# Spreading a reload over sixteen steps and moving a block of table work up by one round, in an eight-core encoder layer

## The edit

The output product's steps load x in sixteen pieces of one 512-column tile each (256 KB), one every fourth step from step 8 to step 68, instead of in two transfers of 2 MB at step 14; the wait of the residual counts all eight pieces of its half. All work on the tables of group `j` (VectorE's, TensorE's and SyncE's) stands one round earlier. The last group's convolution copy thereby comes in round 21 instead of at step 10, and the store of the last table at step 4, a second one beside that of round 21, is gone.

```diff
@@ residual @@
                 if i == 1:
-                    dve.wait_ge(x_back[b], 16)
+                    dve.wait_ge(x_back[b], 16 * DT)
@@ block.sync @@
                 for j in range(4):
+                    if h == 10 + 3 * j:
+                        sp_store_outputs(sp, j)
                     if h == 11 + 3 * j:
-                        sp_store_outputs(sp, j)
+                        sp_store_table(sp, j)
                     if h == 12 + 3 * j:
-                        sp_store_table(sp, j)
-                    if h == 13 + 3 * j:
                         sp_convolution(sp, j)
             for t in range(STEPS):
                 load_half(sp, 2 * t + 8)
                 load_half(sp, 2 * t + 9)
                 if t < NB:
                     store_hidden(sp, HT - 1, t)
-                if t == 4:
-                    sp_store_table(sp, 3)
-                if t == 10:
-                    sp_convolution(sp, 3)
-                if t == 14:
-                    sp.wait_ge(tables_stored, 48 * 4)
-                    for b in range(NB):
-                        sp.dma_start(xres[b], a["x"][b]).then_inc(x_back[b], 16)
+                if t >= 8 and t % 4 == 0 and t < 72:
+                    b, m = divmod(t // 4 - 2, DT)
+                    if t == 8:
+                        sp.wait_ge(tables_stored, 48 * 4)
+                    sp.dma_start(xres[b][:, m, :], a["x"][b, :, m, :]).then_inc(x_back[b], 16)
@@ block.vector @@
             for j in range(4):
-                early[9 + 3 * j] = lambda j=j: prep_inputs(dve, st, j)
-                late[9 + 3 * j] = lambda j=j: prep_outputs(dve, st, j, 0)
-                early[10 + 3 * j] = lambda j=j: prep_outputs(dve, st, j, 1)
-                early[11 + 3 * j] = lambda j=j: prep_taps(dve, st, j)
-                late[11 + 3 * j] = lambda j=j: prep_table(dve, st, j)
+                early[8 + 3 * j] = lambda j=j: prep_inputs(dve, st, j)
+                late[8 + 3 * j] = lambda j=j: prep_outputs(dve, st, j, 0)
+                early[9 + 3 * j] = lambda j=j: prep_outputs(dve, st, j, 1)
+                early[10 + 3 * j] = lambda j=j: prep_taps(dve, st, j)
+                late[10 + 3 * j] = lambda j=j: prep_table(dve, st, j)
@@ block.tensor @@
             for h in range(PLAIN, HT):
-                if h >= 11 and (h - 11) % 3 == 0:
-                    pe_tables(pe, (h - 11) // 3)
+                if h >= 10 and (h - 10) % 3 == 0:
+                    pe_tables(pe, (h - 10) // 3)
                 pe_round(pe, h)
```

## The program it belongs to

```python
def encoder_layer(x, h0_re, h0_im, hist, pos0, p):
    h = x + 0.5 * rms_norm(swiglu(rms_norm(x, p["ffn1_pre_g"]), p["ffn1_w_in"], p["ffn1_w_out"]), p["ffn1_post_g"])
    z = rms_norm(h, p["mix_pre_g"])
    proj = z @ p["w_in"] + p["b_in"]
    ...
    y_ssm, s_re, s_im = s5_branch(u_ssm, h0_re, h0_im, p["ssm_lambda_re"], p["ssm_lambda_im"], p["ssm_log_step"],
                                  p["ssm_b_re"], p["ssm_b_im"], p["ssm_c_re"], p["ssm_c_im"], p["ssm_d"],
                                  p["ssm_w_glu"], p["ssm_b_glu"])
    ...
    merged = g_ssm * y_ssm + g_pool * y_pool
    h = h + rms_norm(merged @ p["w_out"], p["mix_post_g"])
    h = h + 0.5 * rms_norm(swiglu(rms_norm(h, p["ffn2_pre_g"]), p["ffn2_w_in"], p["ffn2_w_out"]), p["ffn2_post_g"])
```

## Where the time went without the edit

| what | value |
|---|---|
| median time (lowest) | 1043.64 us (1042.92 us) |
| time of the profiled execution | 1044.0 us |
| its span on the slowest core (core 4) | 1042.2 us |
| spans of the eight cores | 1020.4 to 1042.2 us |
| TensorE matmul busy | 990.6 us, 95% |
| VectorE busy | 605.8 us, 58% |
| ScalarE busy | 353.3 us, 34% |
| GpSimd busy | 100.9 us, 10% |
| DMA traffic | 170.84 MB, mean 164 GB/s |
| chain of work that ended last | PE 81%, DMA 8%, DVE 6% |

### Profiler output for the unedited kernel

The page is one execution under the profiler, slowest core; times in us unless marked ns, Lnnn a source line. Parts: engine busy times, 40 slices in busy tenths (PEclk is TensorE's granted clock), DMA queues, the critical chain, the costliest instruction groups (busy, mean ns, idle before and its releaser), DMA issues.

```text
span 1042.2 us, 14293 instructions; the slowest of 8 cores (1020.4 to 1042.2 us)
## 1 busy us (share of the span) xinstructions
PE 990.6 (95%) x5372; PEld 859.1 (82%) x5372; DVE 605.8 (58%) x1127; ACT 353.3 (34%) x657; POOL 100.9 (10%) x213
## 2 busy tenths in 40 slices
PE   7999999999999999998979999999995997899997
PEld 7888888888888888876858888888884997899997
DVE  1796668876877869653446468965652953222202
ACT  3553333333233333333444455554340011210000
POOL 0000006800000000000001022310425000000000
PEclk7899999999999999999989999999998898899999
DMA  9211323224343535358997766673189848878880
GB/s 271 70 62 51 105 81 102 61 82 120 107 110 92 148 102 155 93 141 193 251 295 199 193 183 178 173 212 113 46 290 238 298 116 242 288 240 285 280 269 22
DMA packets 79605, 170.84 MB, mean 164 GB/s; under 512 B 13104, under 2 KB 27056, under 8 KB 78768
## 3 DMA queue, kind: packets, MB, share of 16 engines
q1 hardware_dynamic: 77808, 167.54, 55.8%
q10 hardware_dynamic: 1728, 2.38, 0.6%
HBM read 147.38 MB, written 24.61 MB: 165 GB/s over the span
## 4 chain that ended last, share of the span: by engine, by line
PE 81%; DMA 8%; DVE 6%; SPq 1%; ACT 1%; issue 1%; POOL 1%; DVEq 0%; POOLq 0%; ACTq 0%
PE bank L400 19%; PE bank L402 19%; PE bank L401 19%; PE bank L1511 8%; DMA raw_reg_sb<-w_out 6%; PE bank L1537 4%; PE bank L1122 3%; PE bank L1421 2%; PE bank L1452 1%; DMA ring_own_sb<-w_own 1%; DVE ring_parts_sb L343 1%; PE bank L430 1%; PE bank L1237 1%; PE bank L1307 1%; PE bank L1304 1%
## 5 line engine op out<-in xcount | busy, mean ns | idle before, releaser
L343 DVE TENSOR_TENSOR ring_parts_sb<-raw_reg_sb,ring_parts_sb 128x512 fp32r<-128x512 f32 x310 | 214.8, 721 | 178.9 <-ACT ring_parts_sb L338 178.0
L400 PE MATMUL bank<-big_parts_sb,ring_parts_sb 128*128 128x512 f32 x692 | 272.2, 393 | 3.1 <-DVE big_parts_sb L514 2.3
L402 PE MATMUL bank<-big_parts_sb,ring_parts_sb 128*128 128x512 f32 x692 | 270.9, 391 | 0.0
L401 PE MATMUL bank<-big_parts_sb,ring_parts_sb 128*128 128x512 f32 x692 | 270.7, 391 | 0.0
L338 ACT ACTIVATE ring_parts_sb<-raw_reg_sb 128x512 fp32r<-128x512 f32 x310 | 180.8, 624 | 117.6 <-PE bank L402 73.8
L400 PEld LDWEIGHTS bank<-big_parts_sb,ring_parts_sb 128*128 128x128 f32 x692 | 130.9, 189 | 31.4 <-issue 3.4
L402 PEld LDWEIGHTS bank<-big_parts_sb,ring_parts_sb 128*128 128x128 f32 x692 | 130.7, 189 | 27.5
L401 PEld LDWEIGHTS bank<-big_parts_sb,ring_parts_sb 128*128 128x128 f32 x692 | 130.8, 189 | 26.8
L400 PE MATMUL bank<-ring_parts_sb 128*128 128x512 f32 x352 | 139.5, 396 | 12.2 <-DVE ring_parts_sb L343 12.2
L401 PE MATMUL bank<-ring_parts_sb 128*128 128x512 f32 x352 | 138.6, 394 | 0.0
L402 PE MATMUL bank<-ring_parts_sb 128*128 128x512 f32 x352 | 138.3, 393 | 0.0
(11 more groups left out here) (258 smaller groups left out, 1051.1 us busy)
## 6 DMA issues: line engine op xcount, KB each, us to landing
big_own_sb<-w_own SPq DMA_DIRECT2D x68, 512.0 KB, 6.0
raw_reg_sb<-w_gv SPq DMA_DIRECT2D x44, 512.0 KB, 4.4
raw_reg_sb<-w_out SPq DMA_DIRECT2D x88, 256.0 KB, 4.1
raw_reg_sb<-hid_dram SPq DMA_DIRECT2D x88, 256.0 KB, 3.8
ring_own_sb<-w_own SPq DMA_DIRECT2D x35, 512.0 KB, 5.6
tables_dram<-x_reg_sb SPq DMA_DIRECT2D x14, 512.0 KB, 8.1
hid_dram<-ta_sb SPq DMA_DIRECT2D x22, 256.0 KB, 5.1
hid_dram<-tb_sb SPq DMA_DIRECT2D x22, 256.0 KB, 4.8
```

The costliest lines, as they stand in the source:

```text
L343: tt(w_lo[i], src, w_hi[i].bitcast(F32), ALU.subtract).then_inc(w_ready, 1)
L400: nc.tensor.matmul(out, ll, rh_, start=first, stop=False, skip_group_check=again)
L401: nc.tensor.matmul(out, lh, rh_, start=False, stop=False, skip_group_check=again)
L402: return nc.tensor.matmul(out, lh, rl, start=False, stop=last, skip_group_check=again)
```

## Forecast, written ahead of the run

TensorE was taken to bound the kernel almost everywhere, at full clock, starving twice where the change acts. The sum was 1043.6 - 16.2 (both gaps) - 0.7 (before step 0) + 3 (round 8) = 1029.7 us; predicted 1030 us, range 1024 to 1037.

## On the chip

The kernel now needs 1.2% less time.

The changed kernel takes 1030.85 us (median of 4 runs, 1029.01 to 1031.59) against 1043.64 us for the kernel before (1042.92 in another run): 12.8 us less. The ratio is 0.9882, with a 95% interval of 0.9862 to 0.9902, so it is faster by 1.2%, which is clear of the scatter but small.

A forecast was written before the change was run, and what follows sets the result against it.

The forecast's parts named there:

- Both gaps close: Output product's steps, 482 to 500 and 516 to 540 us: TensorE's two starved stretches both go, 16 us less.
- What makes the second gap: Output product's steps, 516 to 540 us: TensorE loses 9.4 us because halves queue behind 4 MB of x in one go.
- Round 8: Moved first table work: VectorE waits for GpSimd until 209.2 us, frees a bank near 213.5 us, costing TensorE about 3 us.
- 0.7 us before step 0: Before the output product's first step: about 0.7 us comes back, as the last table work no longer delays VectorE.
- The other side: Output product's steps and round 8: pieces of x still starve TensorE 1 us each, round 8 loses 6 us; 1048 us.

## Review

### Why the time was right, and which steps to it were not

**The time.** I gave 1030 us (1024 to 1037); 1030.85 us was measured, and the ratio 0.9882 (0.9862 to 0.9902) stands beside the 0.987 of the forecast. Part of that agreement is luck: as the last but one paragraph of this section shows, the steps that I summed brought 3.2 us less than I gave them on the slowest cores, and scatter of 4.3 us behind them made up for it.

**The main cause.** The gain comes from TensorE no longer starving in the first quarter of the output product's 88 steps. Each step uses loads of 256 KB (halves) that SyncE issues up to eight ahead, and TensorE waits when VectorE cannot yet make the low part of one that has not landed. These waits were 4.4 to 13.0 us by core in the kernel before and are none on any core in the changed one. The table transfers that the change takes out of the steps are enough for nearly all of it: with the table work moved and x still in one burst of 4 MB, the ratio was 0.9894 (0.9863 to 0.9925), and the changed kernel's beside it 0.9892 (0.9863 to 0.9921). With x in pieces and the table work left where it was, the ratio was 0.9913 (0.9890 to 0.9935). Either part alone brings most of the gain, and the two do not add up.

**Both gaps close: right.** I read 16.2 us of lost matmuls on core 4, the slowest, in two gaps, one behind the second store of the last table and one behind the load of x, and forecast that both go. From 482 to 500 us TensorE now does 81 matmuls for 50, from 516 to 540 us 107 for 65, at a granted clock of 1.00.

**What makes the second gap: wrong.** I put its 9.4 us down to "the 4 MB of x in one go". That step failed. With the table work moved and x left in one go, TensorE waited 0 to 1.4 us behind x, where the kernel before had 4.4 to 7.8 us. With only the second store left out, 1.4 to 4.2 us remained. So the burst costs TensorE little unless it meets a stock of halves that is already run down. The store (1.15 MB) is part of what runs it down: leaving it out alone took 9.4 us off the longest span of four cores (1054.7 to 1045.3 us), over both gaps. That the convolution copy is the rest is argued and not shown, as no kernel moved it alone: its eight issues hold SyncE's queue for 6.25 us just ahead of x, and the eight halves behind them are issued back to back. Spreading x is enough to close its own gap too (with the pieces alone 0.3 us was left behind x on one core and nothing on the others, while 2.8 to 5.7 us stayed behind the second store on the same chip), but it adds nothing measurable to the table work: 0.9894 and 0.9892. I never priced the copy's issue time, though the trace of the kernel before had it (5.41 us on core 4).

**Round 8: right mechanism, size too small.** A round is the work on one hidden tile of the first feed-forward's input product. I forecast that in round 8, where the first table work now stands, VectorE would wait from 203.8 us for results of GpSimd and free a bank for TensorE only at 213.5 us, at a cost to TensorE of 3 us. It waited from 204.4 to 209.4 us, freed the bank at 214.7 us, and TensorE waited 3.0 to 3.3 us. But the loss was more: from 196 to 222 us core 5 does 93 matmuls where undisturbed it does 116, and 23 matmuls at 4.45 per us are 5.2 us. The granted clock just behind the wait is the rest. By core it cost 3.1 us (cores 2 and 6, 102 matmuls, clock 1.00) to 5.8 us (core 0, 90 matmuls, clock 0.87). In another profiled execution of the same kernel six of the eight cores did 101 or 102 matmuls at a clock of 1.00, so there the forecast size was nearly right. With VectorE's two pieces of table work in round 8 exchanged, so that the one that needs nothing from GpSimd comes first, the wait was gone on every core.

The clock behind the wait, by stretches (busy time and count of TensorE, PEld, DVE, ACT, POOL, then granted clock, DMA share, GB/s). The first four lines are core 0 of the changed kernel, the last one is its core 2:

```profile
208.00:212.00 4.00, 3.49 (x16) 2.56 (x14) 2.73 (x5) 0.00 (x0) 0.89 (x5) 1.00 0.00 0
212.00:216.00 4.00, 1.47 (x4) 1.18 (x5) 3.04 (x5) 1.49 (x3) 0.00 (x0) 0.69 0.00 0
216.00:222.00 6.00, 6.00 (x19) 4.73 (x18) 5.69 (x9) 1.67 (x4) 0.00 (x0) 0.64 0.43 111
222.00:228.00 6.00, 6.00 (x28) 4.98 (x27) 4.92 (x9) 2.27 (x4) 0.00 (x0) 1.00 0.47 155
...
216.00:222.00 6.00, 6.00 (x29) 4.95 (x28) 5.86 (x10) 0.29 (x1) 0.00 (x0) 1.00 0.67 213
```

After 3.0 us without a matmul the granted clock is 0.64 while TensorE is busy again, so for much of that stretch it runs at the lower of its levels, 1.2 instead of 2.4 GHz, and does 19 matmuls where core 2 does 29. From 222 us on the clock is 1.00 again. The Trainium skill, page "TensorE: Matmul & The Clock Gate", section "What's actually happening", says that the throttled clock is the default and that activity releases it; this trace agrees, with 0.64 from 216 to 222 us and 1.00 from 222 to 228 us on core 0.

**0.7 us before step 0: wrong.** I wanted this much back ahead of the output product's first step, where I took the last table work to delay VectorE. The wait before step 0 is one of TensorE for ScalarE's copy (line 658), 0.7 us on every core I read in every kernel, and it stayed. Busy time from 440 to 482 us is 41.31 us before and after.

**The sum.** On the slowest core of each trace the last statistics behind the steps start 10.7 us earlier (763.8 to 753.1 us), near 16.2 less 5.2 and short of the forecast's 13.9 (16.2 and 0.7 less 3). The other 4.3 us of the 15.0 us between the two spans come behind the steps, where two cores are compared that differ: that part took 268.9 to 278.4 us over the cores of the kernel before, and 269.1 to 274.1 us over those of the changed one. In another pair of traces, both from one chip, it took 276.1 us before and 277.6 us after on the slowest cores, so I count it as scatter and not as a gain.

**The other side.** I said the pieces of x might each starve TensorE by 1 us. They cost nothing: in the changed kernel there is no wait for a low part on any core.

### What to carry to other kernels

A burst in a queue that also feeds a matmul stream is priced by what the stock ahead holds when the burst starts, so look at the issue times: loads issued at the pace of use mean a full stock, loads issued back to back mean that it has run down and that part of the cause lies earlier. When two changes aim at one wait, run each alone; the second may add nothing. Work moved up one round meets the engine it depends on one round earlier, and a TensorE wait of 3 us cost 3.1 us on some cores and 5.8 us on another, by the clock behind it. And read the gaps on every core: the slowest core's trace showed 16 us of them, most others half of that.

### What the runs showed of the hardware that I had not expected

The same kernel, before the change, has its gap behind the second store on cores 4 and 5 alone in one trace and on six cores in another; with the pieces alone and the store in place, the gap is on no core of one chip and on all eight of another. In the first trace the cores with the gap moved 203 and 207 GB/s from 476 to 508 us, the others 240 to 254, at nearly the same DMA share (0.92 to 0.96). What decides which cores lose was not found.

Whether a wait of 3.0 to 3.3 us lowers the clock differs between cores of one run: 1.00 on cores 2 and 6, 0.93 on five cores, 0.87 on core 0 (mean from 196 to 222 us). It differs between runs of one kernel too: in the second trace of the changed kernel it fell on two cores and not on six.

While VectorE waited for GpSimd in the changed kernel, GpSimd's small operations (128x16) took 0.22 to 0.25 us each; while VectorE worked, most took 0.55 to 0.69 us. On core 5, the same two lines of the kernel, first with VectorE at work and last with VectorE waiting:

```profile
200.49 0.55 POOL L781 TENSOR_TENSOR x_reg_sb<-x_reg_sb 128x16 f32<-128x16 f32 x1
201.12 0.57 POOL L785 TENSOR_TENSOR x_reg_sb<-x_reg_sb 128x16 f32<-128x16 f32 x1
201.64 0.24 POOL L786 TENSOR_TENSOR x_reg_sb<-x_reg_sb 128x16 f32<-128x16 f32 x1
...
206.73 0.22 POOL L781 TENSOR_TENSOR x_reg_sb<-x_reg_sb 128x16 f32<-128x16 f32 x1
207.03 0.24 POOL L785 TENSOR_TENSOR x_reg_sb<-x_reg_sb 128x16 f32<-128x16 f32 x1
```

The first two lines ran beside VectorE operations that read both inputs from buffers of the kind that GpSimd reads (names in _sb). The third, 0.24 us at 201.64 us, ran beside one that reads one of its two inputs from a bank of matmul results:

```profile
201.50 0.67 DVE L672 TENSOR_TENSOR ta_sb<-ta_sb,bank 128x512 f32<-128x512 f32 x1
```

The Trainium skill, page "SBUF — State Buffer", section "Who interferes with whom", says that GpSimd shares a pair of ports with VectorE and that this is where engines contend; the trace agrees, with 0.22 us beside 0.55 us.
